# Gate norm root taken tile by tile, first tile's gate moved ahead of the fourth tile's copies, first squares moved ahead of the second sigmoid

## What was changed

The root of `ss3` is taken for each tile after its squares, and its reciprocal likewise. ScalarE's load of the SQRT table stands ahead of the first tile's copies. The first tile's scale-and-bias stands before VectorE's part of the fourth tile's `n3_lo`, and its two sigmoids (behind a load of the SIGMOID table) before ScalarE's copies of the fourth tile. In the last loop the first half is squared before the second half's sigmoid and the SQRT load, and the second half after them; the second tile's first scale-and-bias stands before the first tile's last reciprocal. The count of table loads in this part stays eight plus one.

```diff
+            def gate_sigmoid(t, n):
+                half = slice(n * 512, (n + 1) * 512)
+                act.wait_ge(gate_pre, 2 * t + n + 1)
+                act.activation(gate[t % 2][:, half], gate[t % 2][:, half], ACT.Sigmoid).then_inc(gate_ready, 1)
+
             for t in range(NT):
-                if t == 2:
+                if t == 0:
                     table(SQRT)
-                if t == 0:
                     act.wait_ge(gw_lo_ready, KD // 2)
+                if t == NT - 1:
+                    table(SIGMOID)
+                    for n in range(2):
+                        gate_sigmoid(0, n)
                 for g in range(2):
                     act.wait_ge(nrow_mm, 2 * NT + 2 * t + g + 1)
                     act.activation(n3_hi[:, t, 4 * g:4 * g + 4, :], bank(2 * (t % 2) + g).rearrange("p (k t) -> p k t", k=4), ACT.Copy).then_inc(n3_hi_ready, 1)
-                ins = square_sum(t, h_res[:, t, :], y_tok[:, t, 0, :], ss3)
-            chain(ins)
-            root(ss3)
+                chain(square_sum(t, h_res[:, t, :], y_tok[:, t, 0, :], ss3))
+                if t == NT - 1:
+                    table(SQRT)
+                root(ss3[:, t:t + 1])
             for t in range(NT):
-                table(SIGMOID)
-                for n in range(2):
-                    half = slice(n * 512, (n + 1) * 512)
-                    act.wait_ge(gate_pre, 2 * t + n + 1)
-                    act.activation(gate[t % 2][:, half], gate[t % 2][:, half], ACT.Sigmoid).then_inc(gate_ready, 1)
-                table(SQRT)
+                if t:
+                    table(SIGMOID)
                 if t >= 2:
                     act.wait_ge(out_stored[t % 2], 32 * (t // 2))
                 for n in range(2):
                     half = slice(n * 512, (n + 1) * 512)
+                    if t:
+                        gate_sigmoid(t, n)
+                        if n:
+                            table(SQRT)
                     act.wait_ge(h_ready, 3 * NT + 2 * t + n + 1)
                     act.activation(out_rows[t % 2][:, half], h_res[:, t, half], ACT.Square, accum_out=ss4[:, 2 * t + n:2 * t + n + 1]).then_inc(sq_ready, 1)
                 act.wait_ge(sq_ready, 2 * t + 2)
...
+            def gate_scale(t):
+                dve.wait_ge(root_ready, NT + t + 2)
+                chain(dve.reciprocal(rs3[:, t:t + 1], ss3[:, t:t + 1]))
+
+            def gate_bias(t, n):
+                half = slice(n * 512, (n + 1) * 512)
+                dve.wait_ge(gate_mm, 2 * t + n + 1)
+                dve.scalar_tensor_tensor(out=gate[t % 2][:, half], in0=bank(4 + 2 * (t % 2) + n), scalar=rs3[:, t:t + 1], in1=gate_b[:, half], op0=ALU.mult, op1=ALU.add).then_inc(gate_pre, 1)
+
...
                 ins.then_inc(h_ready, 1)
+                if t == NT - 1:
+                    dve.wait_ge(rows_b_in, 32)
+                    gate_scale(0)
+                    for n in range(2):
+                        gate_bias(0, n)
                 lower(t)
-            dve.wait_ge(rows_b_in, 32)
-            dve.wait_ge(root_ready, NT + 2)
-            chain(dve.reciprocal(rs3, ss3))
             for t in range(NT):
+                if t >= 2:
+                    gate_scale(t)
                 for n in range(2):
                     half = slice(n * 512, (n + 1) * 512)
-                    dve.wait_ge(gate_mm, 2 * t + n + 1)
-                    dve.scalar_tensor_tensor(out=gate[t % 2][:, half], in0=bank(4 + 2 * (t % 2) + n), scalar=rs3[:, t:t + 1], in1=gate_b[:, half], op0=ALU.mult, op1=ALU.add).then_inc(gate_pre, 1)
+                    if t and (t, n) != (1, 0):
+                        gate_bias(t, n)
                     dve.wait_ge(gate_ready, 2 * t + n + 1)
                     dve.wait_ge(ple_ready, KE + 2 * t + n + 1)
                     chain(dve.tensor_tensor(gate[t % 2][:, half], ple_proj[:, t, half], gate[t % 2][:, half], ALU.mult))
                     dve.tensor_tensor(h_res[:, t, half], h_res[:, t, half], gate[t % 2][:, half], ALU.add).then_inc(h_ready, 1)
                 dve.wait_ge(sq_ready, 2 * t + 1)
                 dve.tensor_scalar(sq_bias[:, t:t + 1], ss4[:, 2 * t:2 * t + 1], 1.0 / D, RMS_EPS, ALU.mult, ALU.add).then_inc(sq_bias_ready, 1)
-                dve.wait_ge(root_ready, NT + t + 3)
+                if t == 0:
+                    gate_scale(1)
+                    gate_bias(1, 0)
+                dve.wait_ge(root_ready, 2 * NT + t + 2)
                 chain(dve.reciprocal(rs4[:, t:t + 1], rs4[:, t:t + 1]))
```

## The program it belongs to

```python
def rms_norm(x, w):
    xf = x.astype(jnp.float32)
    y = xf * lax.rsqrt(jnp.mean(xf * xf, axis=-1, keepdims=True) + RMS_EPS)
    return (y * w.astype(jnp.float32)).astype(x.dtype)
...
        h = h + hierarchical_moe(rms_norm(h, norm_ffn_w[i]), ...)
        gate = jax.nn.sigmoid(rms_norm(h, norm_ple_w[i]) @ ple_gate_w[i] + ple_gate_b[i])
        h = h + gate * (p[i] @ ple_proj_w[i])
    return rms_norm(h, final_norm_w)
```

## The kernel as it stood

| | us |
|---|---|
| median of 3 runs | 803.76 (803.35 to 804.37) |
| the profiled execution, timed | 805.77 |
| its span in the profile | 804.0 |

### Its profile

How to read it: one execution, slowest core, us unless ns; L and a number is a source line. 1 busy time by engine, 2 the same in 40 slices (tenths; PEclk the granted TensorE clock), 3 DMA queues, 4 the chain that set the end, 5 groups by cost and what they waited for, 6 DMA issues and landing times.

```text
span 804.0 us, 12937 instructions
## 1 busy us (share of the span) xinstructions
PE 707.6 (88%) x5394; PEld 506.7 (63%) x5394; DVE 332.1 (41%) x685; ACT 292.4 (36%) x548; POOL 112.6 (14%) x132
## 2 busy tenths in 40 slices
PE   3999999999879889888899987999999977776993
PEld 3877778976657667666687864555555543433882
DVE  4333352546466677775432460221212111116465
ACT  7322332347375675865502300111101001026274
POOL 0000010034240102116520011111111111000000
PEclk9999999999999999999999987999999999998997
DMA  9233132110001300000082698999999999997002
GB/s 320 77 105 101 59 128 80 53 53 29 1 2 60 151 2 2 2 10 2 2 351 74 235 421 358 414 422 419 421 418 417 422 419 420 413 401 282 2 26 78
DMA packets 42124, 153.80 MB, mean 191 GB/s; under 512 B 5969, under 2 KB 20049, under 8 KB 29009
## 3 DMA queue, kind: packets, MB, share of 16 engines
q1 hardware_dynamic: 37456, 144.49, 45.4%
q0 software_dynamic: 4608, 8.46, 2.8%
HBM read 148.77 MB, written 12.62 MB: 201 GB/s over the span
## 4 chain that ended last, share of the span: by engine, by line
PE 60%; DMA 12%; ACT 10%; DVE 9%; issue 5%; SPq 4%; DVEq 0%; POOL 0%; POOLq 0%; ACTq 0%
PE psum L1572 11%; PE psum L1850 9%; DMA arena<-w_in 8%; PE psum L1756 5%; PE psum L1866 5%; SPq L624 3%; PE psum L1568 3%; PE psum L1934 2%; PE psum L1792 2%; PE psum L1652 2%; PE psum L1705 2%; DVE arena L1278 2%; ACT L844 2%; ACT parts L907 1%; PE psum L1606 1%
## 5 line engine op out<-in xcount | busy, mean ns | idle before, releaser
L1850 PE MATMUL psum<-arena 128*64 128x256 f32 x1024 | 117.4, 387 | 17.5 <-DMA arena<-w_in 16.5
L1572 PE MATMUL psum<-parts 128*128 128x512 f32 x528 | 126.3, 398 | 3.3 <-DVE parts L1203 1.9
L1572 PEld LDWEIGHTS psum<-parts 128*128 128x128 f32 x528 | 99.7, 190 | 28.9 <-issue 8.2
L1850 PEld LDWEIGHTS psum<-arena 128*64 128x64 f32 x1024 | 75.6, 140 | 63.5 <-issue 17.5
L1866 PE MATMUL psum<-arena 128*64 128x512 f32 x256 | 60.2, 613 | 8.0 <-ACT arena L1044 8.0
L1040 ACT ACTIVATE arena<-psum,arena 128x256 f32<-128x256 f32 x16 | 7.6, 474 | 161.7 <-PE psum L1850 161.7
L1405 DVE SCALAR_TENSOR_TENSOR arena<-psum,arena 128x256 f32<-128x256 f32 x16 | 7.7, 484 | 130.0 <-ACT arena L1040 130.0
L1198 DVE TENSOR_TENSOR parts<-arena,parts 128x2048 fp32r<-128x2048 f32 x13 | 29.8, 2293 | 62.5 <-ACT parts L907 62.5
L1278 DVE COPY_PREDICATED arena<-arena,psum 64x256 f32<-64x256 uint32 x80 | 35.4, 442 | 35.5 <-PE psum L1676 34.6
L1934 PE MATMUL psum<-parts 128*128 128x512 f32 x192 | 47.1, 406 | 1.4 <-DVE parts L1462 1.4
L844 ACT ACT_TABLE_LOAD x37 | 47.5, 1283 | 1.4 <-PEq L2007 0.7
(11 more groups left out here) (250 smaller groups left out, 1080.1 us busy)
## 6 DMA issues: line engine op xcount, KB each, us to landing
arena<-w_in SPq DMA_DIRECT2D x64, 1024.0 KB, 23.5
arena<-w2e_in SPq DMA_DIRECT2D x32, 1024.0 KB, 23.5
arena<-w_in_in SPq DMA_DIRECT2D x13, 1024.0 KB, 5.3
arena<-w_out_in SPq DMA_DIRECT2D x2, 2048.0 KB, 10.3
arena<-gate_w_in SPq DMA_DIRECT2D x4, 1024.0 KB, 21.1
arena<-y_rows SPq DMA_DIRECT2D x8, 512.0 KB, 9.0
arena<-x_in SPq DMA_DIRECT2D x4, 512.0 KB, 5.0
arena<-bias_in SPq DMA_DIRECT2D x8, 256.0 KB, 2.9
```

The source lines that it names most:

```text
L1572: ins = pe.matmul(zb, w[:, n % 2, k, c:c + P], h[:, k, :], start=first, stop=last)
L1850: ins = pe.matmul(bank(2 + s)[64 * e:64 * e + 64, m * DE:(m + 1) * DE], x_slot_t[:, k, 64 * e:64 * e + 64], unit(i, m)[:, e, k, :], start= ...
```

## Forecast, written ahead of the run

The late-starting VectorE-ScalarE chain was taken as the bound before, TensorE's last product after. 3.9 us of VectorE's lateness plus 0.4 for the square make 4.3 us, giving 799.4 us, range 798.6 to 800.6.

## Measured

New time over old: 0.9944, so faster.

The changed kernel takes 799.43 us (median of 11 runs, 796.56 to 801.69) against 803.76 us (11 runs, 800.36 to 806.98): a ratio of 0.9944, 95% interval 0.9923 to 0.9964. The predicted time was 799.4 us.

A forecast was written before the change was run, and what follows sets the result against it.

The forecast's parts named there:

- no engine is full: End of the kernel before: no engine full; the last loop is one VectorE-ScalarE chain starting only after the common root.
- the 3.91 us: Fourth tile's second half: TensorE delivers at 791.49 us, VectorE takes it up at 795.40; this lateness was to be gained.
- The fourth tile's square ahead of its second sigmoid: Last tile's end: first half squared earlier, bias to output from 4.61 to about 4.2 us, counted as 0.4 us.
- The price: Before the fourth tile's copies: the moved work costs those copies about half a microsecond, which TensorE needs only much later.
- The rival in which these copies hold up TensorE: Fourth tile: delayed copies hold up transposes and products, which end some 5 us later; time 804.5 us; given little weight.
- The first output: Start of the last loop: the first tile's output comes near 770.0 us, 3.8 us earlier.
- the second tile's early bias: Second tile of the last loop: its early bias takes another 0.8 us off the chain.
- The wait of 1.9 us: Fourth tile's second product: the chain wants it at about 789.6 us, TensorE gives it at 791.49, so the chain waits.
- 789.6: Time in us at which the chain with its lead would want the fourth tile's second product.
- one square in each of the second and third tiles: Later tiles of the last loop: squaring the first half before the second sigmoid saves about 0.42 us per tile.

## Afterwards

### Why the prediction was right

The main cause of the gain: the last loop, a chain of steps between VectorE and ScalarE, starts early enough to reach TensorE's last product, which had lain ready 3.91 us before VectorE took it. From the start of TensorE's last 120 matmuls, which run without a gap, to the start of the last output's scaling ("the stage" below) the kernel takes 36.41 us before and 32.11 us after the change.

- What bounded the kernel before. It was said that the last loop is one chain between VectorE and ScalarE, and that TensorE's last product lies ready 3.91 us before VectorE takes it. With 3.64 us of TensorE's work taken out of the fourth tile, the stage stayed at 36.40 us against 36.41. Right; only the words "no engine is full" don't fit, as TensorE works without a gap for the first 27.89 us of the stage and is still not the limit.
- What bounds it after. The loop got a lead larger than the 3.91 us, so the last bias starts when the last product ends: the trace shows VectorE idle for 1.83 us before it, ended by TensorE. With the same 3.64 us of product taken out of the changed kernel, the stage shortened by 1.94 us and no more, so TensorE was the limit by that much and the chain comes next.
- The size. The measured 4.30 us of the stage are two parts. The lead alone, with every square put back, gave 3.87 us, nearly the 3.91 us that the product had been early. The fourth tile's square ahead of its second sigmoid gave the other 0.43 us (4.61 to 4.18 us from the last bias to the output); 0.4 was predicted. The squares in the second and third tile bring nothing to the time in this kernel, as they only lengthen the wait for TensorE. Where the loop had no lead, the squares alone brought 1.64 us over four tiles.
- The rest of the kernel. The stage taken from the median time leaves 803.76 - 36.41 = 767.35 us before and 799.43 - 32.11 = 767.32 after, so the medians show neither gain nor loss outside the stage. That the median came within 0.1 us of the predicted 799.4 is luck all the same: the runs give the gain only as 2.9 to 6.2 us, and in two other sets of runs the median of the kernel before was 803.4 and 802.85 us.
- The price. The moved sigmoids were expected to hold up the fourth tile's copies by about half a microsecond. The copies start 0.03 us before the products after the change and 0.15 us before them without it (763.45 against 763.60 us), so the price was about 0.12 us, and it fell into the loop's chain, which waits for TensorE later anyway. The rival in which these copies hold up TensorE did not come: the 120 matmuls start 0.79 us after the fourth tile's transposes and take 27.89 us in both traces. Lines of the kernel before:

```profile
762.81 1.04 PE L1792 MATMUL psum<-arena 128*128 128x128 f32 x8
763.45 1.09 ACT L1081 ACTIVATE parts<-psum 128x512 fp32r<-128x512 f32 x2 [4.27 <-PE psum L1792]
```

- Two steps inside the chain were mis-sized, without effect on the time because the wait for TensorE took them up. The first output comes 4.4 us earlier against the products (10.23 to 5.84 us), where 3.8 was predicted; the record doesn't show which step of that forecast was too long. And the second tile's early bias was put at 0.8 us; with it and that tile's square order taken back, the tile took 1.67 us longer, about 1.2 of it the bias. It takes a reciprocal, a bias and the wait for two output scalings out of the way of the next sigmoid, which then starts straight behind its table load. In the other direction each of the third and fourth tiles now has its own reciprocal of 0.16 us in the chain, so that the third takes 8.55 us (774.63 to 783.18), where 8.73 less one square gives 8.31. With only the squares moved, and the reciprocal still common, a tile takes 8.34 (789.82 to 798.16).
- The wait of 1.9 us that the prediction gave to VectorE agrees with the measured 1.94 partly by luck. The chain gained 5.80 us by the fourth tile's second bias, as predicted (795.40 to 789.6), but from other terms: 4.39 us at the first output, 1.48 in the second tile and 0.18 in the third, less 0.25 in the fourth. The prediction's own terms, 3.8 and 0.8 and one square in each of the second and third tiles, add up to 5.44 us, a bias near 790.0 and a wait of 1.5; 789.6 is reached only with a third square, the fourth tile's, which comes after that bias. The time didn't hang on it, since any wait above nothing gives the same end.

The load of the root's table itself left the last tile's path. Before, the 1.28 us load of the root's table stood between the last sigmoid and the first square. After, it runs from 790.90 to 792.18 us beside VectorE's multiply and add, which end at 792.33, and the square waits for them instead. The Trainium skill's page "ScalarE: Activation LUTs" says under "What ACT_TABLE_LOAD costs" that a switch is a load of about 1.28 us plus a drain of about 1.38 us, 2.66 in all. The traces agree with the load (1.28 us, each of the nine in this part of either kernel), but the drain isn't seen: in the kernel before, the last sigmoid ends at 796.80 us, the load starts at 796.82, and the square starts at 798.12 us, 0.02 us after the load's end at 798.10.

```profile
796.17 0.63 ACT L1090 ACTIVATE arena<-arena 128x512 f32<-128x512 f32 x1 [2.15 <-DVE arena L1482]
```

Here the measurement decides, and a switch on the path costs 1.3 us.

The Trainium skill's page "ScalarE: Activation LUTs" advises under "Table sets: the hidden batching unit" to group calls by set, and names relu, copy, identity and abs as cheap functions that every set holds. The trace agrees for the copy: the fourth tile's copies follow the two sigmoids at 761.51 us, and no load comes between. For the square it is the trace that shows it: one stands between two sigmoids (787.67 us, between 785.55 and 790.25) with no load between them, so the new order has the same number of loads as the old.

### What to carry to other kernels

When a loop that consumes an engine's products starts late, read two numbers from the trace: how long each product lay ready before it was taken, which caps what an earlier start can bring, and what follows the last product to the end, which is paid in full once the cap is reached. In this kernel steps taken out of the loop's earlier tiles beyond the cap bought nothing, and a step taken out behind the last product did (0.43 us). An effect of 0.4 us in 800 is below what the run times resolve here, but it is plain when measured inside one trace from a shared mark: the stage took 36.41 and 36.40 us in two kernels that differ only off the path. Keep an eye on what lies ahead of the mark too, which such a measure leaves out.

### What the runs showed of the hardware

The first gate product, 24 matmuls, takes 7.67 us before and 7.89 us after, against 5.76 us for the same product later. TensorE was idle for 5.42 us before and 5.06 us after the change ahead of the first tile's transposes, and the granted clock is at its lower level of 1.2 GHz when the product starts. The two products of the kernel before:

```profile
742.51 7.67 PE L1934 MATMUL psum<-parts 128*128 128x512 f32 x24 [1.41 <-DVE parts L1462]
...
750.82 5.76 PE L1934 MATMUL psum<-parts 128*128 128x512 f32 x24
```

and the first in the kernel after:

```profile
740.23 7.89 PE L1959 MATMUL psum<-parts 128*128 128x512 f32 x24 [1.41 <-DVE parts L1471]
```

Busy time by stretch in the kernel before; the columns are the stretch, its length, the busy time of PE, PEld, DVE, ACT and POOL, and then the granted clock, the DMA share and GB/s:

```profile
742.51:744.00 1.49, 1.49 (x4) 1.20 (x5) 1.46 (x2) 0.26 (x2) 0.00 (x0) 0.50 0.06 25
744.00:745.00 1.00, 1.00 (x4) 0.81 (x3) 0.97 (x1) 0.00 (x0) 0.00 (x0) 0.50 0.04 16
745.00:746.00 1.00, 1.00 (x4) 0.80 (x3) 0.00 (x0) 0.00 (x0) 0.00 (x0) 0.50 0.00 0
746.00:747.00 1.00, 1.00 (x4) 0.77 (x3) 0.00 (x0) 0.00 (x0) 0.00 (x0) 0.68 0.00 0
747.00:748.00 1.00, 1.00 (x6) 0.79 (x6) 0.00 (x0) 0.00 (x0) 0.00 (x0) 1.00 0.00 0
748.00:750.10 2.10, 2.10 (x11) 1.74 (x10) 0.00 (x0) 0.00 (x0) 0.00 (x0) 1.00 0.00 0
```

The clock goes from 0.50 to 1.00 during the product, and from there TensorE is at 2.4 GHz. In each of the seven traces the product starts at 0.50, ends at 1.00 and takes 7.66 to 8.30 us, so it is 1.9 to 2.5 us longer than the same product at the full clock, and the spread of 0.6 us is larger than the 0.43 us of the last tile's square. This lies ahead of the 120 matmuls from whose start the stage was measured. The traces are not mixed at random: it is 7.66, 7.67 and 7.74 us in the three kernels that start the last loop late, and 7.89 to 8.30 us in the four with the lead. With one trace of each kernel it stays open whether the change does this. If it does, the change pays for it ahead of the stage: from VectorE's first addition behind the experts to the last output's scaling the two traces give 63.61 and 59.53 us, a gain of 4.08 and not 4.30, a difference that the medians don't resolve.
